# Moving the eight gate products of a recurrent mixer behind the loop over the state-space quads

**Trace summary.** How to read it: one execution, slowest core, us unless ns; L and a number is a source line. 1 busy time by engine, 2 the same in 40 slices (tenths; PEclk the granted TensorE clock), 3 DMA queues, 4 the chain that set the end, 5 groups by cost and what they waited for, 6 DMA issues and landing times.

```text
span 1165.4 us, 19203 instructions
## 1 busy us (share of the span) xinstructions
PE 1023.3 (88%) x7030; PEld 617.9 (53%) x7031; DVE 566.8 (49%) x1316; ACT 345.4 (30%) x483; POOL 244.4 (21%) x277
## 2 busy tenths in 40 slices
PE   6899999967999967999995599999999999599980
PEld 1444444423676765455454376667666675366650
DVE  5655877966999984544455222222222222122224
ACT  3715665546444432123232011111111111011113
POOL 3000012131122111001101333333323333223230
PEclk9999999988999988999996699999999999799995
DMA  9722257530321325522225576997746469979938
GB/s 371 293 77 72 82 190 216 128 81 5 83 70 40 73 71 186 199 108 91 73 91 167 215 247 211 336 294 218 214 135 184 122 213 309 337 226 336 313 93 297
DMA packets 104627, 205.84 MB, mean 177 GB/s; under 512 B 9912, under 2 KB 39240, under 8 KB 104208
## 3 DMA queue, kind: packets, MB, share of 16 engines
q1 hardware_dynamic: 87280, 175.66, 43.4%
q0 software_dynamic: 14736, 28.66, 11.1%
q10 hardware_dynamic: 2576, 1.07, 0.5%
HBM read 171.49 MB, written 27.05 MB: 170 GB/s over the span
## 4 chain that ended last, share of the span: by engine, by line
PE 70%; DMA 13%; DVE 11%; ACT 4%; issue 2%; SPq 1%; POOL 0%; POOLq 0%; DVEq 0%; ACTq 0%
PE bank L1619 10%; DMA arena<-w 10%; PE bank L1646 10%; PE bank L1628 9%; PE bank L1563 7%; PE bank L1394 6%; PE bank L1386 6%; PE bank L1366 3%; PE bank L1424 3%; PE bank L1454 3%; PE bank L1518 2%; PE bank L1331 2%; DMA arena<-w_mod 2%; PE bank L1439 1%; PE bank L1441 1%
## 5 line engine op out<-in xcount | busy, mean ns | idle before, releaser
L818 ACT ACT_TABLE_LOAD x40 | 51.3, 1283 | 421.9 <-PE bank L1619 421.9
L1619 PE MATMUL bank<-arena 128*64 128x256 f32 x1280 | 149.4, 387 | 19.8 <-DMA arena<-w 18.3
L1289 DVE TENSOR_TENSOR arena<-arena,bank 128x128 f32<-128x128 f32 x80 | 23.0, 287 | 261.7 <-ACT arena L818 208.9
L1628 PE MATMUL bank<-arena 128*64 128x128 f32 x2560 | 146.6, 273 | 0.0
L1646 PE MATMUL bank<-arena 128*64 128x512 f32 x640 | 146.1, 598 | 0.0
L1628 PEld LDWEIGHTS bank<-arena 128*64 128x64 f32 x2560 | 142.6, 137 | 5.7
L1619 PEld LDWEIGHTS bank<-arena 128*64 128x64 f32 x1280 | 93.7, 140 | 86.7 <-issue 46.4
L1563 PE MATMUL bank<-arena 128*128 128x512 f32 x256 | 113.3, 596 | 1.5 <-DVE arena L1146 1.5
L575 POOL DMA_INDIRECT arena<-normed_tokens,arena x42 | 43.0, 1023 | 292.6 <-DVE arena L1266 260.2
L1646 PEld LDWEIGHTS bank<-arena 128*64 128x64 f32 x640 | 42.4, 136 | 75.2 <-issue 75.2
L1563 PEld LDWEIGHTS bank<-arena 128*128 128x128 f32 x256 | 47.6, 190 | 56.9 <-issue 54.0
(11 more groups left out here) (293 smaller groups left out, 1423.6 us busy)
## 6 DMA issues: line engine op xcount, KB each, us to landing
arena<-w SPq DMA_DIRECT2D x48, 2048.0 KB, 16.8
arena<-w_mod SPq DMA_DIRECT2D x16, 1024.0 KB
arena<-w_mod SPq DMA_DIRECT2D x4, 2048.0 KB, 10.2
arena<-arena SPq DMA_DIRECT2D x16, 288.0 KB, 3.8
arena<-x SPq DMA_DIRECT2D x2, 2048.0 KB, 15.7
arena<-w_in SPq DMA_DIRECT2D x2, 2048.0 KB, 21.3
arena<-w_out SPq DMA_DIRECT2D x4, 1024.0 KB, 13.6
arena<-x SPq DMA_DIRECT2D x8, 512.0 KB, 4.6
```

The costliest lines, as they stand in the source:

```text
L818: A(sl, banks[0][:, 0:2 * HC], ACT.Silu).then_inc(S4["sl_ready"], 1)
L1619: mm = nc.tensor.matmul(banks[0][TT * g:TT * g + TT, 0:2 * HC], x_block(k), ew1[s_][:, k, 2 * HC * g:2 * HC * g + 2 * HC], start=(k == 0), ...
L1628: mm = nc.tensor.matmul(banks[1 + c][TT * g:TT * g + TT, 0:HC], x_block(k), ew3[s_][:, k, f0:f0 + HC], start=(k == 0), stop=(k == KD - 1))
```

**Starting point.**

- median of 3 runs: 1168.8 us (1168.35 to 1169.22)
- profiled execution, its own time: 1166.96 us
- span of the profiled execution: 1165.4 us
- mean granted TensorE clock: 0.947
- busy: PE, DVE, ACT, POOL: 1023.3, 566.8, 345.4, 244.4 us
- chain that ended last: PE 70%, DMA 13%, DVE 11%, ACT 4%
- L1131, the gate products: 8 of 1043 to 1079 ns, the first at 301.1 us, the last at 446.1 us

**Computes.**

```python
u_lat, r_lat, q_lat = jnp.split(p_lat, [D_S5, D_S5 + D_LRU], axis=-1)
s5_lat = s5_mixer(u_ctx, u_lat, ...)        # diagonal complex state space, both directions
# rglru_mixer(...), r scanned in column order, both directions:
h_lat = h_lat + linear_scan(a, b, h0, reverse)
out_lat = from_cols(h_lat, rows) * jax.nn.gelu(g_lat)
x = x + ga1 * (jnp.concatenate([s5_lat, lru_lat], axis=-1) @ w_out)
# then the mixture of experts and a final RMSNorm
```

**Patch.** The loop over the quads is closed before the gate product, and a second loop over `q` is opened for it. So the eight products stand one behind the other after the last quad's `pf_ready`, in VectorE's order; their operands, waits and signals are the same as before. Nothing else in the program changes.

```diff
                 me.wait()
                 v.nop().then_inc(pf_ready, 1)
 
+            for q in range(NQ):
                 dve.wait_ge(qj_evac, q + 1)
                 m, h = q // 2, q % 2
                 g_ = gq[:, m].rearrange("p (j row cc) -> p j row cc", j=CH, row=ROWS)[:, 4 * h:4 * h + 4]
                 hv = rS[:, m, 0:SEQ].rearrange("p (cc j row) -> p j row cc", cc=8, j=CH)[:, 4 * h:4 * h + 4]
                 v.tensor_tensor(g_, g_, hv, ALU.mult).then_inc(hs_done, 1)
```

**Outcome.** The edit hardly moved the run time (-0.29%).

| | before | after |
|---|---|---|
| median of 9 runs each, beside each other | 1168.57 us (1167.04 to 1169.92) | 1165.21 us (1163.85 to 1167.84) |
| profiled execution, its own time | 1166.96 us | 1165.1 us |
| span of the profiled execution | 1165.4 us | 1163.5 us |

The ratio is 0.9971, with an interval from 0.9962 to 0.9980: faster by 3.4 us (2.3 to 4.4). The new loop header moves the lines behind it by one: L1131 is now L1132, L1424 is L1425.

A forecast was written before the change was run, and what follows sets the result against it. The prediction took each quad to close through TensorE's lift and then the sum L1106, held by GpSimd in four quads. 4 x 0.72 = 2.9 us of gain gave 1166.0 us, range 1163.3 to 1168.6.

The forecast's parts named there:

- VectorE's busy share: In a quad of about 20.7 us VectorE is busy nearly throughout, yet moving the 1.05 us product gives nothing directly.
- VectorE arrives early at the lift: In each quad VectorE reaches TensorE's lift early, with or without the gate product, so moving it only gives slack.
- The hold by GpSimd: In four quads without transposes of z, L1106 seems held while GpSimd works: 0.72 us each, 2.9 us in all.
- The step from GpSimd's earlier start to its end: In the quad, GpSimd comes about 1.0 us sooner and ends near 371.65, so L1106 starts free of it.
- The tail: Behind the last quad, eight products need about 8 us of VectorE's 13.7 us idle and end before 456.
- the gain passed on to the later stages: Behind the quads: what is gained is passed on, since later stages start from this one's end.
- The risk that didn't come true: Shifted TensorE pauses could place one more quad at the lower clock: about 5 us, 1171 us; chance of slower 0.05.

**Why the prediction was right where it was, and what it missed.**

**The terms.** A quad is one turn of the loop, timed from its first taps (matmuls of TensorE) to the next quad's. The stretch runs from the first quad's taps to the seventh's: six quads, two of them with transposes of `z` on TensorE, four without. In each quad VectorE computes eight turned products (L1104) from TensorE's lift, and their sum (L1106), which the next taps wait for. The factors `bt`, once built by VectorE, release GpSimd's two integer products and TensorE's transposes of `bt`.

**The main cause.** The change gained 3.4 us (1168.57 to 1165.21, ratio 0.9971, 0.9962 to 0.9980), and most of it is one VectorE instruction in four of the eight quads, the sum of the turned products (L1106), which no longer waits for GpSimd. It took 2.2 us there and now takes 1.5: 2.9 us of the 3.17 that the stretch lost in the profiled executions. It isn't the 1.05 us of product taken out of each quad: with the products moved in the same way and only GpSimd released 1 us later, the time was 1169.12 us beside 1169.27 for the kernel before, and with the products left in the quads and only GpSimd's second product cut from 2.32 to 1.25 us, the stretch fell from 124.23 to 121.38 us, against 121.06 with the change.

**VectorE's busy share misleads here.** The prediction said that a VectorE busy for nearly all of a quad still gains nothing directly from a product less, because the quad closes through TensorE's lift. That held: with the products moved and GpSimd released 1 us later, the four quads took 20.75 us, and 20.68 before; and after the change the two quads with transposes of `z`, where the sum had not been held, stayed at 20.8 us. One step was put too strongly: that VectorE arrives early at the lift with the gate product too. In the four quads before the change the eight turned products ran without a pause (3.83 us from 367.92), so VectorE only just kept up with the lift. It has time to spare only after the change, 0.83 us in front of the last four.

**The hold by GpSimd.** The prediction took 0.72 us per quad in four quads from two rows. Its size follows from how far GpSimd reaches into the sum, over five kernels:

| kernel | sum starts | GpSimd ends | overlap | sum takes | longer than 1.49 by |
|---|---|---|---|---|---|
| before | 371.78 | 372.64 | 0.86 | 2.21 | 0.72 |
| before, a quad with z transposes | 351.82 | 351.89 | 0.07 | 1.49 | 0 |
| after | 371.44 | 371.47 | 0.03 | 1.49 | 0 |
| product behind the bt factors | 373.63 | 374.43 | 0.80 | 2.15 | 0.66 |
| products behind, GpSimd 1 us later | 372.81 | 373.82 | 1.01 | 2.36 | 0.87 |
| products behind, GpSimd 2 us later | 310.16 | 311.97 | 1.81 | 3.16 | 1.67 |
| the same, first quad | 289.87 | 290.42 | 0.55 | 1.90 | 0.41 |

Where the sum is longer, it is so by the overlap less 0.14 us. So it doesn't share with GpSimd at a lower rate; it waits for it and then runs in full. What the 0.14 us are wasn't tried. By the Trainium skill, "SBUF — State Buffer", section "Who interferes with whom", a VectorE instruction with two inputs in SBUF contends with a GpSimd instruction that reads SBUF, the lock is exclusive, and the order of issue decides which of the two is blocked. The traces agree, in both directions: with the gate product put where GpSimd had just been released, GpSimd's first product took 3.09 us instead of 2.33, 0.76 more for an overlap of 0.89. By the same section of the Trainium skill a VectorE instruction with at most one input in SBUF, outside the modes that use both ports, doesn't contend with GpSimd. The traces agree here too: the turned products, with one input in PSUM, take 3.83 us for eight with GpSimd at work throughout, and after the change the first four take 1.68 us with GpSimd at work and 1.69 us in the last quad, without it.

**What the prediction missed.** It gave 2.9 us of gain. Its sum left out a second term: `bt` is ready sooner, and TensorE's transposes of it no longer start late: 0.08 us in each of the four quads, 0.3 in all. With it the stretch should fall by 3.2 us, and fell by 3.17; the 0.2 us more in the medians lie within their interval (2.3 to 4.4 us). Both terms together give the length of the four quads in every kernel tried: 19.88 us after the change, plus the length of the hold, plus 0.08 where `bt` comes late. That is 20.68 before, 20.54 with the product behind `bt`, 20.75 and 21.55 with GpSimd later, and 19.96 with GpSimd's work cut, all as measured within 0.01 us. The step from GpSimd's earlier start to its end had only 0.1 us to spare by the prediction's own numbers. In the trace GpSimd started 0.9 us sooner in the quad and not 1.0, and ended 0.03 us after the sum began. This cost nothing, as by the table the first 0.14 us of an overlap don't count; the prediction had no ground for that, so here it was lucky.

**The tail.** The prediction had the eight products fit in VectorE's idle time behind the last quad. They took 7.82 us, ended at 452.05, and 6.97 us of idle time were left before the first GLU product. It also had the gain passed on to the later stages: from the first GLU matmul to the end of the span both kernels took 713.2 or 713.3 us.

**The risk that didn't come true.** The prediction's way to a slower result was another stretch at the lower TensorE clock. The changed kernel has the same low stretch as before behind the seventh taps (0.43 us for a pair of taps' matmuls instead of 0.22), and from those taps to the first GLU matmul both took 32.62 us. With the products behind and GpSimd released 2 us later (1175.58 us beside 1169.27) such a stretch did come: in two quads the mean granted clock was 0.65 and 0.61 over 4.4 us, where the changed kernel has 1.00, and each of the two took 1.6 us more, less than the 5 us that the prediction had put on it. TensorE had idled 2.7 us ahead of the taps in both; but after an equal pause ahead of another quad's taps the clock stayed at 1.00, so what makes it fall stays open.

**What to carry to other kernels.**

When a VectorE instruction has two durations for the same shape, and the long one coincides with work on GpSimd, compare the end of the GpSimd instruction with the start of the long one before taking any other reason; here GpSimd's release 0.9 us sooner cleared the hold, and a release 1 us later brought it back. An engine's work off the chain can matter through whom it releases, and at what moment. And place work by what runs beside it: the gate product put right behind GpSimd's release made GpSimd's first product 0.76 us longer, and the sum was held nearly as long as before (2.15 us, 2.21 before).

**What the runs showed of the hardware that I had not expected.**

- The hold on GpSimd: an integer product of 128x1280 took 3.09 us instead of 2.33 when a 1.05 us VectorE product with both inputs in SBUF had started 0.16 us ahead of it. I had counted on GpSimd to be the one that holds, never the one that is held.
- The length of TensorE's stretch at the lower clock near the end of the quads differs between kernels whose matmuls there are the same: from the seventh quad's taps to the first GLU matmul took 30.90 us with the product behind the bt factors, 32.51 with GpSimd 1 us later, 32.62 before and after the change, 34.00 in the kernel before with GpSimd's work shortened, and 34.06 with GpSimd 2 us later. That is as much as the effect under study, so the quads were judged by the stretch ahead of it. What sets that length wasn't tried.
